# Layer 1's pooling mixer as products with band matrices on overlapping token tiles, joined with residual and router in one pipeline

### Which function is being tuned?

```
def multiscale_pool(h, w, bias, scale):
    hg = h.reshape(b, n, N_POOL_GROUPS, POOL_GROUP)      # 4 groups of 256 features
    for gi, win in enumerate(POOL_WINDOWS):              # (2, 4, 8, 16)
        cs = concatenate([zeros, cumsum(hg[:, :, gi], axis=1)], axis=1)
        lo = clip(t - win // 2, 0, n); hi = clip(t + win // 2, 0, n)
        outs.append((cs[:, hi] - cs[:, lo]) / (hi - lo) - xg)
    y = einsum('bngc,gcd->bngd', stack(outs), w) + bias
    return y.reshape(b, n, D_MODEL) * scale
...
hs = rmsnorm(xs, norm1_g[l]) * (1 + cs1) + ss1
xs = xs + gs1 * multiscale_pool(hs, ...)
hs = rmsnorm(xs, norm2_g[l]) * (1 + cs2) + ss2
aff = softmax(hs @ w_router); g, idx = top_k(aff.T, 2 * n // 16)   # each expert picks its tokens
xs = xs + gs2 * (sum over experts of g * silu(x w_gate) * (x w_up) @ w_down)
```

### Which lines change?

`pool_mixer` and `mixer_and_route(1)` are replaced by one stage, `pool_and_route`. Pooling becomes a product: for each group a constant matrix `bands` [128 tokens, n tokens] holds 1/count where a token lies in the window, minus 1 on the diagonal. So that a tile has the neighbours of its tokens, the 1024 latent tokens are cut into nine overlapping tiles that yield 120, seven times 112, and 120 tokens, with 8 tokens of halo at either side; with the context tile that makes ten (`POOL_TILES`). A tile stays with tokens on partitions until the band product, which turns it at once: PE takes the modulated tile `hb` as the stationary operand and the band as the moving one, and gets features on partitions. The modulation needs shift, scale and gate as rows that are equal on all partitions. These rows, the group weights times gate and scale (`pwg`), the bias row and the router's weights for both token kinds are made at the end of `experts(0)`: SP writes the modulation columns to DRAM (`modrow`) and reads them back spread over the partitions, into the ring slots that the last expert has left, and DVE multiplies. The residual is then one addition of the product to x, with the bias row added by DVE instead of POOL. The result goes to a second buffer `xres2`, since neighbouring tiles still read `xres`; layer 1's experts and the final norm use `xres2`. Layer 0's mixer and the top-k keep their instructions (the code of the top-k moved into two functions).

```diff
+POOL_TILES = [(0, P - EDGE)] + [(P - EDGE + i * (P - 2 * EDGE), P - 2 * EDGE) for i in range(7)] + [(N_LAT - P + EDGE, P - EDGE), (0, N_CTX)]
...
                     if mods:
+                        sp.wait_ge(S["modc_done"], 3 * D // MB + 1)
+                        for cond in range(2):
+                            sp.dma_start(modrow[cond].rearrange("(n p) -> p n", p=P), modc[:, SECT:SECT + 3 * DC, cond],
+                                         allow_slow_non_contiguous=True).then_inc(modrow_out, 16)
+                        sp.wait_ge(S["up_mm"], NJ * E - 1)
+                        sp.dma_start(bands[:], a["bands"]).then_inc(pool_in, 16)
+                        sp.dma_start(pwg[:, 0], a["pool_w"][0].rearrange("g (c p) d -> p g c d", p=P)).then_inc(pool_in, 16)
+                        sp.dma_start(wr1[:], a["router_w"][1].rearrange("(c p) e -> p c e", p=P)).then_inc(pool_in, 16)
+                        sp.dma_start(psrow[:], a["pool_scale"].rearrange("l d -> (l d)").partition_broadcast(P)).then_inc(pool_in, 16)
+                        sp.dma_start(pbrow[:], a["pool_b"].rearrange("l g d -> (l g d)").partition_broadcast(P)).then_inc(pool_in, 16)
+                        sp.dma_start(n1row[:], a["norm1_g"][1].partition_broadcast(P)).then_inc(pool_in, 16)
+                        sp.wait_ge(modrow_out, 32)
+                        for cond in range(2):
+                            for x, n in ((srow, SHIFT1), (grow, SCALE1), (gprow, GATE1)):
+                                sp.dma_start(x[:, cond], modrow[cond, n * D:(n + 1) * D].partition_broadcast(P)).then_inc(pool_in, 16)
...
+                        dve.wait_ge(pool_in, 16 * 12)
+                        for cond in range(2):
+                            step.count(nc.vector.scalar_tensor_tensor(grow[:, cond], grow[:, cond], 1.0, n1row[:], ALU.add, ALU.mult))
+                            step.count(nc.vector.tensor_tensor(gprow[:, cond], gprow[:, cond], psrow[:], ALU.mult))
...
+                        for cond in (1, 0):
+                            step.count(nc.vector.tensor_tensor(brow[:, cond], gprow[:, cond], pbrow[:], ALU.mult))
+                            for g in range(4):
+                                row = gprow[:, cond, g * GROUP:(g + 1) * GROUP].unsqueeze(1).to_broadcast([P, 2, GROUP])
+                                step.count(nc.vector.tensor_tensor(pwg[:, cond, g], pwg[:, 0, g], row, ALU.mult))
...
+                    for s in range(NT + 4):
+                        r = s - 3 if 3 <= s <= NT + 2 else None
+                        if s < NT:
+                            band(s, r)
...
+                        if 1 <= s <= NT:
+                            product(s - 1, 0)
+                        if 2 <= s <= NT + 1:
+                            turn_x(s - 2)
+                        if s >= 4:
+                            turn_aff(s - 4)
+                        if 1 <= s <= NT:
+                            product(s - 1, 1)
...
+                    for s in range(NT + 3):
+                        if s < NT:
+                            pT_out(s)
+                        if s >= 3:
+                            soft(s - 3)
+                        if 2 <= s <= NT + 1:
+                            xT_out(s - 2)
+                        if s + 2 < NT:
+                            square1(s + 2)
+                        if 1 <= s <= NT:
+                            normalise(s - 1)
...
+                    for s in range(NT + 4):
+                        if s + 1 < NT:
+                            modulate(s + 1)
+                        if s < NT:
+                            bias(s)
+                        if 3 <= s <= NT + 2:
+                            logits(s - 3)
+                        if 1 <= s <= NT:
+                            residual(s - 1, 0)
+                        if 3 <= s <= NT + 2:
+                            affinity(s - 3)
+                        if s >= 4:
+                            affinity_row(s - 4)
+                        if 1 <= s <= NT:
+                            residual(s - 1, 1)
...
-        hw = nc.alloc_sbuf_tensor_at("hw", [P, DC, WIDE], F32, offset=big_at)
-        pool_mixer(hw, ring_at)
...
-        mixer_and_route(1, Tiles(), late_at)
+        pool_and_route(late_at)
```

482 lines of the change are left out of this document (336 added, 146 removed).

### Where does the old version spend its time?

The page is one execution under the profiler, slowest core; times in us unless marked ns, Lnnn a source line. Parts: engine busy times, 40 slices in busy tenths (PEclk is TensorE's granted clock), DMA queues, the critical chain, the costliest instruction groups (busy, mean ns, idle before and its releaser), DMA issues. The chain is left out here.

```text
span 3569.9 us, 60494 instructions
## 1 busy us (share of the span) xinstructions
PE 3219.5 (90%) x23962; PEld 3082.2 (86%) x23962; DVE 1653.6 (46%) x2874; ACT 795.1 (22%) x1816; POOL 335.3 (9%) x430
## 2 busy tenths in 40 slices
PE   6999999998939999999999995366999999999995
PEld 3888888897839999999999995256999999999995
DVE  5666666667554443443444444754233233233232
ACT  3555555555300001001001102130100100100111
POOL 2000000000100001000100101520100100010011
PEclk9999999999969999999999997677999999999997
DMA  6111111112349888887888861166788688688683
GB/s 208 40 35 51 51 51 51 50 43 92 130 158 332 304 283 274 313 300 256 306 302 272 286 241 60 52 226 231 241 296 290 232 295 290 230 297 290 231 284 118
DMA packets 420448, 722.27 MB, mean 202 GB/s; under 512 B 15985, under 2 KB 340242, under 8 KB 420402
## 3 DMA queue, kind: packets, MB, share of 16 engines
q1 hardware_dynamic: 397904, 670.02, 53.6%
q0 software_dynamic: 15200, 38.94, 4.5%
q10 hardware_dynamic: 7298, 12.73, 1.3%
HBM read 673.40 MB, written 48.23 MB: 202 GB/s over the span
## 5 line engine op out<-in xcount | busy, mean ns | idle before, releaser
L1600 PE MATMUL bank<-ex_xT,ring 128*128 128x144 f32 x11264 | 1393.9, 287 | 15.7 <-issue 8.5
L1600 PEld LDWEIGHTS bank<-ex_xT,ring 128*128 128x128 f32 x11264 | 1387.1, 191 | 23.6 <-issue 23.5
L1617 PE MATMUL bank<-ex_hid,ring 128*128 128x144 f32 x5632 | 699.2, 286 | 0.0
L1617 PEld LDWEIGHTS bank<-ex_hid,ring 128*128 128x128 f32 x5632 | 692.7, 190 | 0.0
L1639 ACT ACTIVATE ex_ge<-bank 128x432 f32<-128x432 f32 (+1 forms) x128 | 64.2, 501 | 1297.3 <-PE bank L1600 1297.3
L1702 DVE RECIPROCAL ex_t<-ex_t 128x432 f32<-128x432 f32 (+1 forms) x128 | 336.3, 2628 | 4.5
L1701 DVE TENSOR_SCALAR ex_t<-ex_ge 128x432 f32<-128x432 f32 (+1 forms) x128 | 46.9, 366 | 610.5 <-ACT ex_ge L1639 610.5
L1647 ACT ACTIVATE ex_yT<-bank,modc 128x128 f32<-128x128 f32 x256 | 95.4, 373 | 766.8 <-PE bank L1617 766.8
L1721 DVE TENSOR_SCALAR ex_yeC<-bank,valC 128x128 f32<-128x128 f32 x32 | 11.2, 350 | 548.8 <-PE bank L1631 548.8
L1546 POOL DMA_INDIRECT xres_lat<-ex_ye,ex_si x32 | 51.8, 1618 | 1703.3 <-ACT ex_ye L1653 1703.3
L921 DVE TENSOR_REDUCE nm<-bank 128x1 f32<-128x1152 f32 x144 | 176.4, 1234 | 72.1 <-PE bank L671 72.1
(11 more groups left out here) (220 smaller groups left out, 3204.0 us busy)
## 6 DMA issues: line engine op xcount, KB each, us to landing
ring<-in_expert_w_gate SPq DMA_DIRECT2D x96, 1536.0 KB, 8.6
ring<-in_expert_w_up SPq DMA_DIRECT2D x96, 1536.0 KB, 12.4
ring<-in_expert_w_down SPq DMA_DIRECT2D x96, 1536.0 KB, 12.1
ring<-in_expert_w_gate SPq DMA_DIRECT2D x32, 1024.0 KB, 6.2
ring<-in_expert_w_up SPq DMA_DIRECT2D x32, 1024.0 KB, 8.7
...
```

The lines of the kernel that those rows point to most:

```text
L1600: last = nc.tensor.matmul(bank[:, banks[j % 2], f * CAP:(f + 1) * CAP], wv[:, c, f * P:(f + 1) * P], xT[:, c], start=(c == 0), stop=(c == ...
L1617: last = nc.tensor.matmul(bank[:, YB[m // 3], (m % 3) * CAP:(m % 3 + 1) * CAP], wv[:, q, m * P:(m + 1) * P], hid[:, f], start=(f == 0), st ...
```

### How fast was the old version?

| | us |
|---|---|
| median of three runs | 3574.26 (3572.41 to 3575.1) |
| the profiled execution, its time | 3571.72 |
| its span from first to last instruction | 3569.9 |
| granted PE clock, mean of the span | 0.953 |
| PE busy, share of the span | 90% |
| DVE, ACT, POOL busy | 46%, 22%, 9% |

### What was expected?

PE was taken to bound the new loop at 8.7 us per step. The old 197.8 us less the new stage's 106.8 and a 0.7 later start saves 90.3: 3481.4 profiled, 3484 median, forecast 3478 to 3491, range 3474 to 3508.

### Did it help?

New time over old: 0.9728, so faster.

The changed kernel takes 3476.82 us (median of four runs, 3475.76 to 3477.8), the one before 3574.36 beside it: a ratio of 0.9728 with a 95% interval of 0.9711 to 0.9745, or 97.5 us. The forecast was 3484 in a range of 3474 to 3508. The profiled execution took 3477.22 us with a span of 3475.3, so the two profiled spans are 94.6 us apart.

What follows compares the result with a forecast made beforehand.

Steps and rivals of the forecast that it cites:

- step 10: Step of the new tile loop without a band product, forecast to end 94.6 us after the stage's first load.
- The fill: Start of the new stage, PE's clock low, up to the first pooled product's end, forecast at 20.3 us.
- the period: Time per step of the new tile loop, taken as PE's summed work of 8.7 us; steps 4 to 9 run at it.
- the drain: From the last residual half to the top-k, forecast as before at 11.4 us, router at the low clock included.
- PE is thus the longest by 1.8 us: In the new tile loop, PE's 8.7 us per step against ACT's 6.9, DVE's 5.9 and POOL's 2.
- longest circle: Chain of waits in the tile loop from residual half to modulation, 7 to 9 us, holding PE only if over 8.7.
- Rival 2: ACT with POOL's roots sets the tile loop's period, 9.5 to 11 us, adding 6 to 18: 3490 to 3502; chance 0.14.
- 0.997 us: Average of POOL's small root step beside DVE's two-SBUF-tile pass in the earlier final norm, used to estimate longer roots.
- The rows: Rows made in the last expert: loads landing at 2174, DVE passes 2175.6 to 2189.8, stage starting 0.7 us later.
- price of a small piece: Cost of each 4-byte piece in the modulation column writes, 384 per DMA engine: 0.05 us, 0.23 kept for the range.
- Rival 3: PE stays at its lower clock in the tile loop, periods up to 16.6 us, adding 63 us: 3547; chance 0.04.
- rival 5: Shorter fill, PE's clock rising before the second band or for the last router: 4 to 8 us less, 3478; chance 0.07.

Runs made afterwards that it cites:

- e4: Changed kernel with PE doing only the first of the two pooled products of every group: 3483.50 us, ratio 0.9742 to the kernel before.
- e8: Changed kernel with the eight router products of a step behind its eight band products instead of alternating with them: ratio 0.9732 to the kernel before.
- e9: Changed kernel with ACT's scaled copy of the tile before put last in ACT's step, behind both squares: ratio 0.9712 to the kernel before.
- e12: Changed kernel with DVE's three 1024-column passes per tile reading one SBUF tile, gain, shift and bias rows left out: ratio 0.9713 to the kernel before.
- e3: Changed kernel with the two writes of the modulation columns in 4-byte pieces issued four times over: ratio 0.9862 to the kernel before.
- e1: Changed kernel with row, band and weight loads and DVE's row products moved from the last expert to the new stage's start: 3524.44 us, ratio 0.9862.
- e6: Changed kernel with half the pooled product left out and ACT's scaled copy one step later, behind the copy of x turned: 3473.40 us, ratio 0.9723.
- e7: Changed kernel with unread PE products added, 18 behind the last expert and 4 behind the router's bias: ratio 0.9737 to the kernel before.

### Why was the prediction right, and where its steps were off?

**The stage.** Forecast 106.8 us from the first load to the top-k, measured 103.36. Step by step, counted from the first load:

| end of | forecast | measured |
|---|---|---|
| first tile in SBUF | 4.0 | 3.3 |
| first modulation | 8.8 | 8.0 |
| first pooled product | 20.3 | 20.6 |
| step 2, up to the next band | 27.1 | 27.6 |
| step 3 | 35.6 | 36.2 |
| step 9 | 87.8 | 85.5 |
| step 10 | 94.6 | 91.7 |
| last residual half | 95.4 | 92.6 |
| first search of the top-k | 106.8 | 103.4 |

The fill was right within 0.8 us, low clock included, partly because its errors cancel: modulation ended 0.8 us early, and the second band and first product, at 2204.08 and 2207.60, took 3.5 and 4.1 us where the forecast's steps leave 3.1 and 3.8 without saying from what rows. The term that was mis-sized is **the period**: 8.7 forecast, 8.18 measured, 3 us over six steps, and 0.6 in step 10. I had added the lengths of the groups of products as the timeline gives them (1.9, 1.85, 3.62, 1.07, 0.27). They overlap at their ends: in the earlier trace rows the turn of the affinities starts at 2334.53 and the next product at 2334.63, though the turn is 0.27 long. By start to start the new step is 8.00 on PE. Distances between starts are to be added, not lengths. The last 0.6 us are the drain, 10.8 against 11.4.

**What bounds the loop.** "PE is thus the longest by 1.8 us" was wrong in a way that the time didn't show. PE needs 8.00, and the circle over ACT, POOL's stretched root and DVE's passes is 8.18; the forecast had put ACT at 6.9, or 7.7 to 8.9 with the stretch as the far end, and had taken PE. e4, e8, e9 and e12 show it: ACT's lap stays 8.18 when PE's work is cut or moved about and becomes 8.00 when the scaled copy leaves the circle or when passes and root grow shorter. The prediction's longest circle has nearly all its members, but ends at the modulation; it lacks the link from there to POOL, where the modulation holds up the root of the other tile. Rival 2 was thus the mechanism, at a price of 0.18 us per step. Its 9.5 to 11 us had no working: the prediction's own sum for ACT ends at 8.9. Of that, the root was right at its far end (up to 3.0 us forecast, a wait of 2.95 measured), and ACT's other work, 5.9 in lengths, is 5.23 by starts. The 0.997 us it went by is a mean of nine steps, two of which took 0.19 us and six 1.28 or 1.29. That the two laps lie only 0.18 us apart, so that taking the wrong one cost almost nothing, was luck. That PE would be near 95% busy in full steps at a clock of 1.00, 8.7 us apart, was right in the first two.

**The rows.** SP's wait to 2142.0, DVE's first pass at 2175.6, its end near 2189.8 (2188.5) and no wait for a DMA were all met. The rows landed at 2169.05 and not at 2174, since the twelve loads went faster than 32 us: 27. The price of a small piece, 0.05 us chosen, is 0.047 (e3). The gap ahead of the stage grew by 0.39 us, 0.7 forecast, though not for the reason given: DVE ended 2.6 us ahead of the stage, and POOL's scatter issues were slowed beside DVE. e1, without DVE's passes there, has the gap of before, 15.35 against 15.40.

**PE's clock.** Rival 3 gave it a chance of 0.04 and did not come true, since the changed loop happens to fill PE. Its 16.6 us for a step at the low clock has no working in the prediction. e4, e6 and e7 show how near it was: it fell behind gaps of 0.76 + 0.66 us in e4 and 1.32 + 0.38 in e7, and stayed up behind 0.81 + 0.38 in the change. I had the price (a step at half the clock) and the wrong occasion: the narrow passes of the loop ran at 1.00, and the clock fell behind gaps. In e4 full and low clock take turns, in laps of 8.18 and 10.96 us. The Trainium skill (TensorE: Matmul & The Clock Gate, HAM oscillation — how this bites in real kernels) tells of a loop whose clock falls again in every pass because a DMA wait of 3 to 5 us stands between bursts of products. The traces agree in kind, with waits for ACT of 1.4 us in all.

**The sum.** 94.4 us less in the stage and 94.6 in the span, 90.3 forecast. The other 3 of the 7 us between 3484 and 3476.8 are the two medians: the forecast laid the new one 2.5 us above the profiled run, as before, and it lay 0.4 below. 3476.8 is outside the forecast's own 3478 to 3491 by 1 us and in the part of the range that rival 5 had been given, but not by its mechanism: the fill wasn't shorter, the period was.

**Where the 94 us come from.** No run splits them. By the windows the pooling stage's 92.7 us and the gate rows' 19.8 are gone as stretches of their own: their work now runs inside the tile loop or in the last expert, and the fill and one more period for the tenth tile are paid for it. e1 says that 48 us would be lost if the new rows weren't ready.
